# Zero fills behind the eighth gate row, and another order of TensorE's work at the expert entry

**Profile.** The page is one execution under the profiler, slowest core; times in us unless marked ns, Lnnn a source line. Parts: engine busy times, 40 slices in busy tenths (PEclk is TensorE's granted clock), DMA queues, the critical chain, the costliest instruction groups (busy, mean ns, idle before and its releaser), DMA issues.

```text
span 725.8 us, 7482 instructions
## 1 busy us (share of the span) xinstructions
PE 648.3 (89%) x2596; PEld 357.0 (49%) x2596; DVE 358.2 (49%) x715; ACT 160.6 (22%) x414; POOL 95.5 (13%) x120
## 2 busy tenths in 40 slices
PE   3799999999949999999999899995999999999910
PEld 3343574345525555567777744442744444444400
DVE  3325453421425665347555626857444455554337
ACT  6000200002022221226656713222100101010013
POOL 1042100131100301020322310111100000000040
PEclk9999999999969999999999999998799999999965
DMA  8999815804964288999300249415799999999266
GB/s 290 386 272 329 323 54 184 311 1 146 381 241 146 109 355 297 421 358 420 141 1 13 105 170 389 195 65 198 299 320 362 369 339 370 361 365 395 86 231 260
DMA packets 63908, 182.48 MB, mean 251 GB/s; under 512 B 5655, under 2 KB 19343, under 8 KB 59781
## 3 DMA queue, kind: packets, MB, share of 16 engines
q1 hardware_dynamic: 54088, 157.53, 59.4%
q0 software_dynamic: 4384, 12.48, 5.0%
q10 hardware_dynamic: 5404, 12.06, 4.3%
HBM read 122.71 MB, written 59.30 MB: 251 GB/s over the span
## 4 chain that ended last, share of the span: by engine, by line
PE 82%; DVE 6%; DMA 5%; issue 2%; ACTq 2%; SPq 1%; ACT 1%; POOL 1%; DVEq 0%; POOLq 0%
PE PS L1559 23%; PE PS L1938 15%; PE PS L1954 8%; PE PS L1792 7%; PE PS L1551 5%; PE PS L1707 5%; PE PS L1779 2%; PE PS L1590 2%; DMA PR<-in_w_ada 2%; ACTq L782 2%; DMA PR<-scratch_mod 1%; PE PS L1686 1%; PE PS L1922 1%; PE PS L1736 1%; PE PS L1500 1%
## 5 line engine op out<-in xcount | busy, mean ns | idle before, releaser
L1559 PE MATMUL PS<-RING,hT 128*128 128x512 f32 x400 | 182.2, 604 | 0.8 <-DVE hT L1019 0.8
L1559 PEld LDWEIGHTS PS<-RING,hT 128*128 128x128 f32 x400 | 74.3, 193 | 87.5 <-issue 86.8
L1938 PE MATMUL PS<-PR,RING 128*128 128x512 f32 x192 | 86.8, 602 | 1.2 <-DVEq L1392 1.2
L1792 PE MATMUL PS<-RING,hT 128*128 128x512 f32 x160 | 72.7, 600 | 0.0
L1938 PEld LDWEIGHTS PS<-PR,RING 128*128 128x128 f32 x192 | 36.4, 193 | 44.1 <-issue 44.1
L1792 PEld LDWEIGHTS PS<-RING,hT 128*128 128x128 f32 x160 | 29.0, 190 | 30.5 <-issue 30.5
L1954 PE MATMUL PS<-PR,TMP 128*128 128x512 f32 x96 | 43.2, 592 | 0.0
L1707 PE MATMUL PS<-RING,hT 128*128 128x256 f32 x160 | 36.9, 384 | 0.7 <-ACT TMP L850 0.6
L1551 PE MATMUL PS<-hT,RING 128*128 128x512 f32 (+3 forms) x128 | 37.1, 449 | 0.0
L940 ACT ACTIVATE TMP<-PS 128x256 f32<-128x256 f32 x16 | 6.2, 385 | 131.5 <-PE PS L1938 131.5
L996 DVE TENSOR_TENSOR TMP<-PS,TMP 2x512 f32<-2x512 f32 x24 | 16.4, 682 | 36.6 <-PE PS L1590 32.1
(11 more groups left out here) (327 smaller groups left out, 912.9 us busy)
## 6 DMA issues: line engine op xcount, KB each, us to landing
scratch_xs<-fnorm SPq DMA_DIRECT2D x16, 2560.0 KB, 20.8
PR<-in_w_gate_up SPq DMA_DIRECT2D x12, 2048.0 KB, 19.1
PR<-in_w_ada SPq DMA_DIRECT2D x20, 1024.0 KB, 10.2
RING<-in_w_in SPq DMA_DIRECT2D x14, 1024.0 KB, 7.4
PR<-in_w_down SPq DMA_DIRECT2D x12, 1024.0 KB, 21.6
hT<-in_w_gate_up SPq DMA_DIRECT2D x4, 2048.0 KB, 18.2
scratch_xs<-RING ACTq DMA_DIRECT2D x16, 512.0 KB, 10.2
RING<-scratch_xs SPq DMA_DIRECT2D x56, 128.0 KB, 12.1
```

The costliest lines, as they stand in the source:

```text
L1559: last = mm(PS[:, bank, :], hTv[:, k, t * P:(t + 1) * P], ring[:, ci % 2, k, :], start=(k == 0), stop=(k == KD - 1))
L1792: last = mm(PS[:, i % 4, :], hTv[:, k, t * P:(t + 1) * P], ring[:, (WOUT + q) % 2, k, :], start=(k == 0), stop=(k == KD - 1))
L1938: last = mm(PS[:, 4 + b, :], xgT[:, b, k, :], gub[s][:, k, :], start=(k == 0), stop=(k == KD - 1))
```

**Timings so far.**

| what | before |
|---|---|
| median of three runs | 735.43 us (728.24 to 737.33) |
| the profiled execution's own time | 727.59 us |
| its span | 725.8 us |
| TensorE matmul busy | 648.3 us (89%) |
| VectorE busy | 358.2 us (49%) |
| ScalarE busy | 160.6 us (22%) |
| DMA moved | 182.48 MB, mean 251 GB/s |
| chain that ended last | TensorE 82%, VectorE 6%, DMA 5%, issue 2%, ScalarE's queue 2% |

**Reference program.**

```python
h = rmsnorm(xp, norm_mix[l]) * (1.0 + sc1) + sh1
q_m, k_m, v_m, o_m, gates, q_d, k_d, v_d = project(h, w_in[l], b_gate[l])
h_m, C_ctx, n_ctx, m_ctx = mlstm_bidirectional(q_m, k_m, v_m, gates, zC, zn, zm)
h_d = blocked_diff_attention(q_d, k_d, v_d, lam)          # latent tokens: q_d, k_d get axial rotary
xp = xp + g1 * mix_output(h_m, o_m, h_d, lam_init, mlstm_norm[l], diff_norm[l], w_out[l])
h = rmsnorm(xp, norm_ffn[l]) * (1.0 + sc2) + sh2
...
expert_idx = grp[:, None] * EXPERTS_PER_GROUP + top_i     # top 2 of 4 experts in the best of 4 groups
comb = jnp.sum(one_hot(expert_idx, N_EXPERTS) * (top_p * p_grp)[..., None], axis=1)
for e in range(N_EXPERTS):
    a, u = jnp.split(x @ w_gu[e], 2, axis=-1)
    y = y + comb[:, e:e + 1] * ((jax.nn.silu(a) * u) @ w_dn[e])
```

**Modification.** No zero fill is issued ahead of the eighth gate row: three stand behind that row, five behind the tenth, and eight (four before) behind the loads of the modulation rows. At the expert entry TensorE computes the ranks of the last tile before it transposes rows; it then does expert 0's transposes, expert 0's one-hot matmuls and expert 1's transposes, and starts expert 0's gate-up, in the middle of which stand expert 1's one-hot matmuls. VectorE's addition for expert 1 stands behind other work of it, and the first round of the expert loop is written out on TensorE, so that its loop begins with the second.

```diff
-    ZERO_AFTER = {3: (0, 1, 2, 3), 7: (4, 5, 6), 9: (7, 8, 9, 10, 11)}
+    ZERO_AFTER = {7: (0, 1, 2), 9: (3, 4, 5, 6, 7)}
...
                 load_rows()
-                for e in range(12, NE):
+                for e in range(8, NE):
                     zero_rows(e)
...
         for b in range(2):
-            act.wait_ge(first_done, b + 1)
+            act.wait_ge(first_done, 2 * b + 1)
...
-        for b in range(2):
+        def add_last_tile(b):
+
             dve.wait_ge(xrow_copied, b + 1)
-            dve.wait_ge(first_done, b + 3)
+            dve.wait_ge(first_done, 2 * b + 2)
...
+        add_last_tile(0)
...
         dve.wait_ge(fnorm_loaded, 16)
+        add_last_tile(1)
...
-        for s in range(2):
-            pe.wait_ge(xq_in[s], 16)
-        pe.wait_ge(x1_ready, 2 * NT)
-        for b in range(2):
+        ranks(NT - 1)
+
+        def first_rows_T(b):
+
+            pe.wait_ge(xq_in[b], 16)
+            pe.wait_ge(x1_ready, 2 * NT)
             for k in range(KD):
                 last = tr(PS[:, 2 * b + k // 4, (k % 4) * P:(k % 4 + 1) * P], xrow[:, b, k::KD], ident[:])
             last.then_inc(first_done, 1)
-        ranks(NT - 1)
-        pe.wait_ge(x1T_ready, 2 * NT)
-        for b in range(2):
+
+        def last_tile_rows(b):
+
             pe.wait_ge(onehot_ready, b + 1)
-            if b == 1:
+            if b == 0:
+                pe.wait_ge(x1T_ready, 2 * NT)
+            else:
                 pe.wait_ge(xrow_copied, 1)
             for k in range(KD):
                 last = mm(PS[:, (4 if b == 0 else 0) + k // 4, (k % 4) * P:(k % 4 + 1) * P], h2[(NT - 1) % 3][:, k::KD],
                           onehot[:, b], start=True, stop=True)
             last.then_inc(first_done, 1)
-        pe.wait_ge(rounds_ready, 1)
-        n_rounds = pe.value_load(rnd[0:1, 0:1], min_val=1, max_val=ROUNDS)
+
+        first_rows_T(0)
+        last_tile_rows(0)
+        first_rows_T(1)
...
+        def expert_pair(qd, s2, first=False):
...
+                for k in range(KD):
+                    last = mm(PS[:, 4 + b, :], xgT[:, b, k, :], gub[s][:, k, :], start=(k == 0), stop=(k == KD - 1))
+                    if first and b == 0 and k == 3:
+                        last_tile_rows(1)
...
+        expert_pair(0, 0, first=True)
+        expert_pair(0, 1)
+        pe.wait_ge(rounds_ready, 1)
+        n_rounds = pe.value_load(rnd[0:1, 0:1], min_val=1, max_val=ROUNDS)
+        with pe.Fori(1, n_rounds * QUADS) as qd:
             for s2 in range(2):
...
+                expert_pair(qd, s2)
```

More of the change, by code:

```diff
@@ L1929, in _ @@
             pe.sem_inc(dn_done[s], 1)
-        with pe.Fori(0, n_rounds * QUADS) as qd:
-            for s2 in range(2):
[L1932 to L1962, removed]
@@ new lines, in expert_pair @@
+        def expert_pair(qd, s2, first=False):
+            for b in range(2):
+                s = 2 * s2 + b
+                pe.wait_ge(xgT_ready, qd * 4 + (2 * s2 + b + 1))
+                pe.wait_ge(wg_in[s], qd * 16 + 16)
+                pe.wait_ge(hid_ready, qd * 4 + (2 * s2 + b + 1))
+                for k in range(KD):
+                    last = mm(PS[:, 4 + b, :], xgT[:, b, k, :], gub[s][:, k, :], start=(k == 0), stop=(k == KD - 1))
+                    if first and b == 0 and k == 3:
+                        last_tile_rows(1)
+                    if b == 1 and k == 3:
+                        pe.wait_ge(hid_ready, qd * 4 + (2 * s2 + 3))
+                        pe.wait_ge(hidT_ready, qd * 4 + (2 * s2 + 2))
+                        for k_ in range(2):
+                            th = tr(PS[:, 6, k_ * P:(k_ + 1) * P], hid[:, 0, k_::2], ident[:])
+                        th.then_inc(hid_T, 1)
+                last.then_inc(gu_done[s], 1)
+            for b in range(2):
+                s = 2 * s2 + b
+                pe.wait_ge(hidT_ready, qd * 4 + (2 * s2 + b + 3))
+                pe.wait_ge(wd_in[s], qd * 16 + 16)
+                pe.wait_ge(yo_ready, qd * 4 + (2 * s2 + b + 1))
+                for q in range(2):
+                    for k in range(2):
+                        last = mm(PS[:, 2 * b + q, :], hidT[:, b, k, :], dnb[s][:, k, q * 512:(q + 1) * 512],
+                                  start=(k == 0), stop=(k == 1))
+                    if b == 0 and q == 0:
+                        pe.wait_ge(hid_ready, qd * 4 + (2 * s2 + 4))
+                        for k_ in range(2):
+                            th = tr(PS[:, 6, 256 + k_ * P:256 + (k_ + 1) * P], hid[:, 1, k_::2], ident[:])
+                        th.then_inc(hid_T, 1)
+                last.then_inc(dn_done[s], 1)
```

**Outcome.** New time over old: 0.974, so faster.

The changed kernel takes 712.72 us (median of four runs, 712.66 to 714.03) against 732.87 us before (four runs beside it, 728.24 to 737.33). The ratio is 0.974, with an interval of 0.969 to 0.978: about 20 us, or 2.6%, faster.

What follows compares the result with a forecast made beforehand. Where the change acts first, TensorE was taken to be bound by ScalarE, held at a store behind zero fills. Store wait 11 + entry 4 = 15 us off the profiled 727.6; from the median 735.4 it came to 718 us, range 709 to 728.

Steps and rivals of the forecast that it cites:

- they end near 208, where the third store comes free: Before the change: four 2.5 MB fills from 181.63 us take about 27 us at 381 GB/s; ScalarE's third store queues behind them.
- The store wait: Near 200 us: without fills ahead of ScalarE's stores, TensorE's 12.2 us rotary wait shrinks; 9 to 13 us off, 11 likeliest.
- The small stores: ScalarE's state stores: they keep some cost of their own even with no fills ahead, so 9 to 13 us go.
- The eight fills at the end: Behind the last gate row's five fills: some 27 us more after 350 us, free because DMA engines are 0.05 busy.
- The entry, 4 us: Expert entry: ranking first and moving expert 1's one-hots into gate-up together save about 4 us.
- Starts about 0.5 us sooner: Expert entry: with ranks computed first, TensorE's work starts about 0.5 us sooner.
- Lets them run at full clock, 2 instead of 3.9 us: Expert 1's one-hots, moved inside gate-up, run at full clock and take 2 us instead of 3.9.
- Moving expert 1's one-hots into gate-up hides the second: Expert entry: the move hides TensorE's second wait, 1.2 us, which stood between the one-hots and gate-up.
- ranking first: Expert entry: computing ranks before the transposes hides the first wait, TensorE's 0.7 us for VectorE.
- The entry's gain reaches the end: Expert loop: TensorE is busy all the time there, so the entry's about 4 us reach the kernel's end.
- the strongest way to the other side: Expert loop, DMA 0.92 busy: weights 5 us late in each of four rounds, tiny stores keeping their wait: 750 us.
- The base: Starting time for the 15 us gain: profiled 727.6 us, timed runs 728 to 737, median 735.4; 718 us came from the median.

**Why the prediction was right, and where it was wrong.**

The time forecast was 718 us, between 709 and 728, and 712.72 us was measured. The main cause is shown: four zero fills of 2.5 MB stood ahead of three state stores, and ScalarE, which issues those stores, was held at the third, of 32 bytes, for 11.80 us; TensorE then waited 12.2 us for a rotary result that ScalarE had to start. With the fills alone moved, the store took 1.57 us, the wait 1.0 us, and the kernel 719.23 us beside 731.0. With the fills left in place and the stores issued between the first fills and the next, the wait was gone as well and the kernel took 716.94 us. With three fills ahead the store took 7.24 us. So it was the issue of a store that cost, not the fills' traffic: with the stores issued later TensorE stayed busy throughout 200 to 215 us while 350 GB/s of fills ran. The shorter expert entry is the second part: alone it took 5.5 us off the median.

The Trainium skill, "DMA: Bandwidth & Descriptors", section "Issuing engines are not separate DMA queues", says that DMAs started by different engines end on the same 16 DMA engines and interleave. The traces agree: in the kernel before, from 180 to 206.8 us, the DMA engines moved 9.45 MB of SyncE's queue and 0.44 MB of ScalarE's, and a store of 32 bytes issued by ScalarE came free only 25.2 us after SyncE had begun to issue its four fills, 20.6 us after three. It did not wait until the fills had ended, as the prediction had it ("they end near 208, where the third store comes free"), nor until they thinned out: when it came free at 206.83 us, 1.27 MB of SyncE's queue were still to be moved, the DMA held 402 to 416 GB/s until 209 us, and the traffic ended near 211; with three fills 0.29 MB were left. What sets the moment, and how much the two stores ahead of it in ScalarE's own queue have to do with it, is left open.

Point by point:

- The store wait, sized at 11 us with its slow restart: the mechanism held, the term was too small. The traces give 13.1 us, 11.2 of them in the issue of the stores and 1.9 in the slow restart. The small stores kept less of a cost than allowed for (2.6 us of issue, 1.0 us of TensorE's time), and with so short a wait the granted clock stayed full, where before it was 0.50, the lower of its two levels, from 210.2 to 214 us.
- The eight fills at the end, held to be free: right. From the wait's end to the last expert choice the traces differ by 0.15 us, though the fills ran on until about 365 us.
- The entry, 4 us: the sum was about right (4.7 us in the traces; 5.5 us in the medians with the entry changed alone), and that is luck, for three of its four reasons failed. "Starts about 0.5 us sooner": TensorE's transposes begin 0.7 us behind the expert choice in both kernels, since the ranks now stand there. "Lets them run at full clock, 2 instead of 3.9 us": expert 1's one-hots took 3.69 us at a granted clock of 1.00, against 3.95 before. Their weights are every eighth column of a tile; with neighbouring columns as weights the same 16 instructions took 1.78 us, and a weight load 192 ns in place of 337. "Moving expert 1's one-hots into gate-up hides the second" wait: the gate-up still began 1.45 us after expert 0's one-hots had ended, for VectorE's addition, and expert 1's transposes filled about 1 us of that; with the one-hots put ahead of the gate-up the whole entry was 0.7 us shorter than with them inside.
- What the entry gained: 0.9 us, the wait between ranks and one-hots, which ranking first did hide; and, in place of the terms that failed, 1.9 us, as expert 0's transposes take 1.80 us where those of both experts took 3.65, and expert 1's fall into the wait; and 1.7 us in the gate-up, 3.70 + 6.87 us now and 12.23 before, when the granted clock was 0.59 and then 0.50 in it until about 524.5, behind stops of TensorE of 0.6 and 1.2 us; the one-hots and the wait ahead of the gate-up make the rest, 0.2 us. In the changed kernel the clock was full from 500.8 us on; a full clock at the gate-up came with TensorE working from the ranks on with one stop of 0.56 us in its matmuls.
- "The entry's gain reaches the end", and the strongest way to the other side, in which the earlier entry makes the loop's weights late by 5 us in each of four rounds: the second does happen, but costs little here. From the first down matmul to the end of the last the changed kernel took 0.96 us more. TensorE stopped there twice at the gate-up, for 0.5 us in all, where the trace before has no stop. The profile names nothing that it waited for, but the landings do: two loads of gate-up weights (2 MB each) landed at 655.67 and 663.07 us, and TensorE went on at 655.76 and 663.13. The seven stops of two other kernels, 2.6 us in all with the fills alone moved and 5.9 us with expert 1's one-hots put ahead of the gate-up, likewise ended 0.06 to 0.13 us after such a landing. So part of what is gained ahead of this loop can be lost again to its weight loads.
- The base: 15 us off the profiled 727.6 is 712.6, but the median before was 5 to 8 us above that trace, and 718 was put between. Before, the four runs spread over 9 us. The two traces show 13.6 us, or 16.4 without the 2.8 us that the changed kernel's trace lost ahead of 48 us; the rest of the 20 us has no cause shown. What made the upper runs slow has no trace: a longer store wait is one reading, late weights in the expert loop another. With the fills alone moved, and the store no longer held in the trace, the runs still spread from 716.74 to 725.53 us, so the store wait is likely not the whole of it.

On the strided weights, the Trainium skill, "SBUF — State Buffer", section "Door 1: The DMA port swizzle", says that a read which goes on to a new 16-byte line with each element pays a penalty. Every eighth float32 is 32 bytes on, and the trace agrees for the one-hots: 337 ns a load and not 192. The step alone does not make this price: the transposes at the entry also take every eighth column of their rows as weights (`xrow[:, b, k::KD]`), and their loads took 202 ns in the median; at the full clock eight of them took 0.89 us with the one-hots put ahead of the gate-up. What sets the two apart is left open.

**What to carry to other kernels.**

A store can cost its engine the issue as well as the traffic: if an engine on the critical path issues small stores, see in its queue's rows how long each issue lasts, and what bulk transfers another engine has just started; move either one. For a term "this will run faster at full clock", first see in a row at full clock what sets the pace of that instruction; for the one-hot matmuls with strided weights here it was the weight load.

**What was not expected of the hardware.**

- Four fills that ran beside TensorE's work cost TensorE nothing (15.00 of 15 us busy at 350 GB/s, with the stores issued later); the same fills ahead of a store of 32 bytes cost a wait of 12.2 us. The store came free while 1.27 MB were still to be moved for SyncE.
- A wait that the profile puts to "issue" can be one for a load: each of nine such stops in the expert loop ended 0.06 to 0.13 us after a load of weights had landed.
- In these one-hot matmuls a float32 weight load of 128 x 128 that reads every eighth element took 337 ns, a contiguous one 192 ns, and this pace hides the clock: 16 one-hot instructions with strided weights took 3.9 us where the mean granted clock was 0.75 to 0.82 and 3.7 us where it was 1.00. A transpose's load with the same step took 202 ns.
